# Sparse attention of a hybrid decoder: softmax sums from a 65th value column, selection by the value at the rank

### What does this kernel compute?

```python
def _dsa_attend(q, qi, wi, pos_q, k, v, ki, topk):          # topk = 256, 6 heads, 2 key heads, head size 64
    dots = jnp.einsum('nthd,nsd->ntsh', qi, ki) * IDX_DIM ** -0.5      # 8 index heads
    score = jnp.einsum('ntsh,nth->nts', jax.nn.relu(dots), wi) * IDX_HEADS ** -0.5
    score = jnp.where(admissible[None], score, -jnp.inf)
    _, sel = lax.top_k(score, topk)
    ...
    s = jnp.einsum('ntkgd,ntjkd->ntkgj', qg, kg) * HEAD_DIM ** -0.5
    s = jnp.where(sel_ok[:, :, None, None, :], s, -jnp.inf)
    p = jax.nn.softmax(s, axis=-1)
    return jnp.einsum('ntkgj,ntjkd->ntkgd', p, vg).reshape(N, T, B_Q)
```

### What was edited?

The value table gets a column of ones for each key head, so that the weighted sums carry the softmax sum as a 65th column; the reciprocal is taken from there, in the slot in which the head is copied out. The threshold search still counts and takes the eight largest of the rest; instead of replacing values in the row, it picks the one value at the wanted rank, and the bias compares the row with it. The test whether the slow search is needed now stands behind the pick. The trial counts aim one higher (252.5).

```diff
-        ikT, bkT, bv = sb("ikT", [P, SEQ]), sb("bkT", [P, SEQ]), sb("bv", [P, NT, P])
+        ikT, bkT, bv = sb("ikT", [P, SEQ]), sb("bkT", [P, SEQ]), sb("bv", [P, NT, P + 2])
...
             pool.memset(bq[:, :, :, :], 0.0).then_inc(cleared, 1)
+            for at in (0, P + 1):
+                pool.memset(bv[:, :, at:at + 1], 1.0).then_inc(ones_set, 1)
...
-                    mm = pe.matmul(OP[n % 2][:, 0:HD], PT[:, m % 2, b, :], bv[:, 4 * g + b, s * HD:(s + 1) * HD],
+                    mm = pe.matmul(OP[n % 2][:, 0:HD + 1], PT[:, m % 2, b, :],
+                                   bv[:, 4 * g + b, s * (HD + 1):(s + 1) * (HD + 1)],
...
                     act.wait_ge(max_ready, n + 1)
-                    if n >= 2:
-                        act.wait_ge(inv_ready, n - 1)
-                act.activation(S[:, n % 3, a:b], S[:, n % 3, a:b], ACT.Exp, scale=-1.0, bias=negm[:, p:p + 1],
-                               accum_out=lparts[:, p, big:big + 1]).then_inc(exp_done, 1)
+                act.activation(S[:, n % 3, a:b], S[:, n % 3, a:b], ACT.Exp, scale=-1.0, bias=negm[:, p:p + 1])\
+                    .then_inc(exp_done, 1)
...
             def out(n):
...
-                act.wait_ge(pv_done, first_chunk[n + 1])
                 act.wait_ge(inv_ready, n + 1)
...
             def inverse(n):
-                p, pieces = n % 2, first_exp[n + 1] - first_exp[n]
-                dve.wait_ge(exp_done, first_exp[n + 1])
-                dve.tensor_scalar(ljunk[:, 0:pieces], lparts[:, p, 0:pieces], 1.0, None, ALU.mult, ALU.add,
-                                  accum_out=lsum[:, p:p + 1]).then_inc(l_summed, 1)
+                p = n % 2
+                at = HD if n % HEADS // 3 else 0
+                dve.wait_ge(pv_done, first_chunk[n + 1])
                 if n >= 2:
                     dve.wait_ge(o_out, n - 1)
-                dve.wait_ge(l_summed, n + 1)
-                dve.reciprocal(linv[:, p:p + 1], lsum[:, p:p + 1]).then_inc(inv_ready, 1)
+                dve.reciprocal(linv[:, p:p + 1], OP[p][:, at:at + 1]).then_inc(inv_ready, 1)
...
                 if k == COUNTS - 1:
-                    link(dve.tensor_scalar(c(DEV), c(CNT), -AIM, None, ALU.add))
-                    link(dve.tensor_tensor(c(DEV), c(DEV), c(DEV), ALU.mult))
-                    link(dve.tensor_scalar(c(BAD), c(DEV), 16.0, None, ALU.is_gt))
-                    dve.sem_inc(asked, 1)
                     return
...
-                    dve.tensor_scalar(vals[:, :], signs[:, 8:16], c(CNT), -FAR, ALU.is_lt, ALU.mult)
+                    dve.tensor_scalar(vals[:, :], signs[:, 8:16], c(CNT), None, ALU.is_equal)
...
             def take(t):
-                L = P * (t + 1)
-                link(dve.tensor_tensor(vals[:, :], vals[:, :], top8[:, :], ALU.add))
-                link(dve.match_replace(Y[:, 0:L], vals[:, :], Y[:, 0:L], FAR))
+                link(dve.tensor_tensor_reduce(pick[:, :], vals[:, :], top8[:, :], 1.0, 0.0, ALU.mult, ALU.add, c(KTH)))
+                link(dve.tensor_scalar(pick[:, 0:7], top8[:, 0:7], c(KTH), None, ALU.is_gt, ALU.add, accum_out=c(RK)))
+                link(dve.tensor_scalar(c(BAD), c(RK), c(CNT), float(TOPK), ALU.add, ALU.not_equal))
+                dve.sem_inc(asked, 1)
...
-                link(dve.tensor_scalar(bias[:, 0:L], Y[:, 0:L], -2.9e38, NEG, ALU.is_gt, ALU.mult))
+                link(dve.tensor_scalar(bias[:, 0:L], X[:, t % 2, 0:L], c(KTH), NEG, ALU.is_le, ALU.mult))
...
-                    if g == 0 and n >= LOOK:
-                        inverse(n - LOOK)
...
+            for s, (n, g) in enumerate(in_order):
+                inverse_if_last(turned_at(s - 2))
+                if n < NH and g < n_chunks(tile_of(n)):
+                    biased(n, g)
...
```

More of the change, by code:

```diff
@@ L755, in _ @@
                     out(u)
-AIM, COUNTS, SLOW_ROUNDS = 251.5, 8, 24
+AIM, COUNTS, SLOW_ROUNDS = 252.5, 8, 24
 PIECE = 1024
@@ L857, in attend_sparse @@
         n = len(pieces(t))
-        first_step.append(first_step[-1] + 79 + SLOW_STEPS + (COUNTS + n if n > 1 else 0))
+        first_step.append(first_step[-1] + 77 + SLOW_STEPS + (COUNTS + n if n > 1 else 0))
     ring, ring_users = {}, []
@@ L897, in attend_sparse @@
         mc, mjunk, negm = sb("mc", [P, 2, 8]), sb("mjunk", [P, 2, 8]), sb("negm", [P, 2])
-        lparts, ljunk, lsum, linv = sb("lparts", [P, 2, 4]), sb("ljunk", [P, 4]), sb("lsum", [P, 2]), sb("linv", [P, 2])
+        linv = sb("linv", [P, 2])
         col = sb("col", [P, 72])
@@ L909, in attend_sparse @@
         OP = [ctx.enter_context(nc.psum_tensor(f"p_OP{i}", [P, 512], F32)) for i in range(2)]
-        const_in, cleared, passed = sem("const_in"), sem("cleared"), sem("passed")
+        const_in, cleared, ones_set, passed = sem("const_in"), sem("cleared"), sem("ones_set"), sem("passed")
         keys_in = [sem(f"keys_in{g}") for g in range(4)]
@@ L918, in attend_sparse @@
             sem(n) for n in ("s_ready", "relu_done", "idx_added", "s_biased", "max_ready"))
-        exp_done, l_summed, inv_ready, p_turned, pT_ready, pv_done, o_out = (
-            sem(n) for n in ("exp_done", "l_summed", "inv_ready", "p_turned", "pT_ready", "pv_done", "o_out"))
+        exp_done, inv_ready, p_turned, pT_ready, pv_done, o_out = (
+            sem(n) for n in ("exp_done", "inv_ready", "p_turned", "pT_ready", "pv_done", "o_out"))
         step, stats, asked, told, picked = (sem(n) for n in ("step", "stats", "asked", "told", "picked"))
@@ L953, in keys @@
                         .then_inc(keys_in[g], 16)
-                sp.dma_start(bv[:, 8 * g:8 * g + 8, :], outs["dsa_v"][rows, :].rearrange("(t p) c -> p t c", p=P))\
+                sp.dma_start(bv[:, 8 * g:8 * g + 8, 1:P + 1], outs["dsa_v"][rows, :].rearrange("(t p) c -> p t c", p=P))\
                     .then_inc(keys_in[g], 16)
@@ L1059, in _ @@
             pe.wait_ge(const_in, 128)
+            pe.wait_ge(ones_set, 2)
             pe.wait_ge(keys_in[0], KEYS_IN[0])
@@ L1128, in out @@
                     act.wait_ge(stored[t % 2], 16 * (t // 2))
-                act.wait_ge(pv_done, first_chunk[n + 1])
                 act.wait_ge(inv_ready, n + 1)
                 h = n % HEADS
-                act.activation(o[:, t % 2, h * HD:(h + 1) * HD], OP[p][:, 0:HD], ACT.Copy, scale=linv[:, p:p + 1])\
+                at = 0 if h // 3 else 1
+                act.activation(o[:, t % 2, h * HD:(h + 1) * HD], OP[p][:, at:at + HD], ACT.Copy,
+                               scale=linv[:, p:p + 1])\
                     .then_inc(o_out, 1)
@@ L1181, in inverse, with inverse_if_last @@
             def inverse(n):
-                p, pieces = n % 2, first_exp[n + 1] - first_exp[n]
-                dve.wait_ge(exp_done, first_exp[n + 1])
-                dve.tensor_scalar(ljunk[:, 0:pieces], lparts[:, p, 0:pieces], 1.0, None, ALU.mult, ALU.add,
-                                  accum_out=lsum[:, p:p + 1]).then_inc(l_summed, 1)
+                p = n % 2
+                at = HD if n % HEADS // 3 else 0
+                dve.wait_ge(pv_done, first_chunk[n + 1])
                 if n >= 2:
                     dve.wait_ge(o_out, n - 1)
-                dve.wait_ge(l_summed, n + 1)
-                dve.reciprocal(linv[:, p:p + 1], lsum[:, p:p + 1]).then_inc(inv_ready, 1)
+                dve.reciprocal(linv[:, p:p + 1], OP[p][:, at:at + 1]).then_inc(inv_ready, 1)
+            def inverse_if_last(at):
+                if at and at[1] == n_chunks(tile_of(at[0])) - 1:
+                    inverse(at[0])
             def add_index(t, k):
@@ L1369, in _ @@
             dve.wait_ge(passed, 1)
[L1370 to L1373, removed]
-                    if g == 0 and n >= LOOK:
-                        inverse(n - LOOK)
[L1376 to L1383, removed]
+            for s, (n, g) in enumerate(in_order):
+                inverse_if_last(turned_at(s - 2))
+                if n < NH and g < n_chunks(tile_of(n)):
+                    biased(n, g)
+                for t, k in index_share(n, g):
+                    add_index(t, k)
+                for i in parts_here(n, g):
+                    part(n // HEADS + 1, *i)
+                if ends_here(n, g):
+                    finish(n // HEADS + 1)
+                if (n, g) == slots[0][-1]:
+                    all_seen()
+            for s in range(len(in_order) - 2, len(in_order)):
+                inverse_if_last(turned_at(s))
 def attend_sampled(nc, ins, outs, scr):
@@ L2173, in shape_tables @@
     edge = -TIE * (SEQ + 1)
-    signs = np.tile(np.concatenate([[-1, 1, 1, -1, 3, 5, 0, 0], TOPK - np.arange(1, 9),
+    signs = np.tile(np.concatenate([[-1, 1, 1, -1, 3, 5, 0, 0], TOPK - np.arange(8),
                                     [0, 0, -edge, edge]]), (P, 1)).astype(f)
```

### What did one profiled run look like?

The page is one execution under the profiler, slowest core; times in us unless marked ns, Lnnn a source line. Parts: engine busy times, 40 slices in busy tenths (PEclk is TensorE's granted clock), DMA queues, the critical chain, the costliest instruction groups (busy, mean ns, idle before and its releaser), DMA issues. The chain is left out here.

```text
span 6384.5 us, 79818 instructions
## 1 busy us (share of the span) xinstructions
PE 5857.3 (92%) x25717; PEld 3530.6 (55%) x25717; DVE 3725.4 (58%) x10857; ACT 2855.0 (45%) x6064; POOL 91.9 (1%) x172
## 2 busy tenths in 40 slices
PE   9999999998999976778889999999999999997998
PEld 4555555555667654445555565566666667543443
DVE  2111111112655557888888888888888887163554
ACT  1222222222545554455565666666666665321332
POOL 0000000000000010000000000000000000000000
PEclk9999999999999998899999999999999999788999
DMA  3111111115000012110000000000000000213443
GB/s 139 57 46 57 46 57 54 49 55 161 30 28 33 30 48 77 36 36 29 21 13 7 12 7 13 7 7 7 7 7 10 6 3 4 101 54 120 146 157 117
DMA packets 221254, 301.93 MB, mean 47 GB/s; under 512 B 38098, under 2 KB 176914, under 8 KB 220754
## 3 DMA queue, kind: packets, MB, share of 16 engines
q1 hardware_dynamic: 208514, 256.79, 12.6%
q0 software_dynamic: 12368, 40.71, 1.7%
HBM read 189.92 MB, written 120.08 MB: 49 GB/s over the span
## 5 line engine op out<-in xcount | busy, mean ns | idle before, releaser
L429 PE MATMUL t_zp<-t_w,t_xT 128*128 128x456 f32 (+1 forms) x3696 | 1412.0, 541 | 6.7 <-DVE t_w L363 6.0
L1028 PE MATMUL p_SC<-p_ikT,p_iq 128*128 128x512 f32 (+3 forms) x2272 | 1103.0, 589 | 256.0 <-DVE p_mc L1172 253.7
L1055 PEld LDWEIGHTS p_OP<-p_bv,p_PT 128*128 128x128 f32 x6336 | 866.9, 198 | 387.0 <-issue 341.4
L429 PEld LDWEIGHTS t_zp<-t_w,t_xT 128*128 128x128 f32 x3696 | 695.9, 190 | 662.7 <-issue 654.7
L1104 ACT ACTIVATE p_relu<-p_SC 128x512 f32<-128x512 f32 (+3 forms) x1136 | 629.8, 564 | 613.2 <-PE p_SC L1028 506.2
L1019 PE MATMUL p_SC<-p_bkT,p_bq 128*128 128x512 f32 (+3 forms) x1728 | 851.3, 575 | 26.1 <-DVE p_mc L1172 26.0
L1028 PEld LDWEIGHTS p_SC<-p_ikT,p_iq 128*128 128x128 f32 x2272 | 419.3, 196 | 824.4 <-DVE p_mc L1172 468.4
L1055 PE MATMUL p_OP<-p_bv,p_PT 128*128 128x64 f32 x6336 | 832.4, 274 | 9.8 <-ACT p_PT L1095 9.7
L1095 ACT ACTIVATE p_PT<-p_TP 128x512 f32<-128x512 f32 (+3 forms) x864 | 485.1, 562 | 480.2 <-PE p_TP L1045 479.0
L1240 DVE TENSOR_SCALAR_CACHE_REDUCE p_Y<-p_X,p_col 128x1024 bf16<-128x1024 f32 (+7 forms) x624 | 686.3, 1104 | 1.5
L1205 DVE SCALAR_TENSOR_TENSOR p_X<-p_relu,p_iw,p_X 128x1024 f32<-128x1024 f32 (+7 forms) x546 | 608.1, 1114 | 89.4 <-ACT p_relu L1104 82.2
(11 more groups left out here) (245 smaller groups left out, 5443.0 us busy)
## 6 DMA issues: line engine op xcount, KB each, us to landing
scr_qkT<-t_qT SPq DMA_DIRECT2D x33, 960.0 KB, 3.7
scr_part<-w_o POOLq DMA_DIRECT2D x96, 198.0 KB, 2.2
f_part<-scr_part SPq DMA_DIRECT2D x32, 594.0 KB, 4.7
t_x<-in_x_prompt SPq DMA_DIRECT2D x32, 512.0 KB, 3.8
f_gate<-scr_gate SPq DMA_DIRECT2D x32, 512.0 KB, 7.5
f_x<-in_x_prompt SPq DMA_DIRECT2D x32, 512.0 KB, 3.5
out_y_p<-f_y POOLq DMA_DIRECT2D x32, 512.0 KB, 6.8
p_iq<-scr_qkT SPq DMA_DIRECT2D x120, 128.0 KB, 2.9
```

The lines of the kernel that those rows point to most:

```text
L429: mm = pe.matmul(bank(u, p, c)[:, 0:n], xT[:, p, k, :], w[:, k, a:a + n], start=(k == 0), stop=(k == KD - 1))
L1028: pe.matmul(bank(ring["I", t, k])[:, 0:w], iq[:, t % 2, h, :], ikT[:, 512 * c:512 * c + w], start=True, stop=True).then_inc(s_ready, 1)
L1055: mm = pe.matmul(OP[n % 2][:, 0:HD], PT[:, m % 2, b, :], bv[:, 4 * g + b, s * HD:(s + 1) * HD], start=(g == 0 and b == 0), stop=(last and ...
```

### What were the times without the change?

| | before |
|---|---|
| median of 3 runs | 6337.09 us (6336.35 to 6340.17) |
| profiled execution, its own time | 6386.15 us |
| profiled execution, span | 6384.5 us |
| busy over the span | PE 92%, weight loads 55%, VectorE 58%, ScalarE 45% |
| 3800 to 4100 us, in the sparse stage | PE 282.99, VectorE 260.52, ScalarE 185.64 of 300 us |
| 2500 to 2700 us, early tiles of it | PE 144.66, VectorE 165.30, ScalarE 92.13 of 200 us |

### What was expected?

TensorE was taken to bound the sparse stage, waiting almost only for VectorE, the second limit. 45 us (late tiles) + 24 (early) - 5 (column) - 15 (wait) gave about 50 us faster, 6287 us, between 6235 and 6330.

### Did it help?

The edit cost 4.8% of the run time.

The changed kernel takes 6636.49 us (median, 6634.31 to 6671.21) against 6336.72 us before: a ratio of 1.0485, 95% interval 1.0458 to 1.0512. It is about 300 us slower; the forecast was 50 us faster.

What follows compares the result with a forecast made beforehand.

Steps and rivals of the forecast that it cites:

- the moved test: VectorE's search: the rank's value costs a few column operations, about what the removed deviation test cost.
- a term that was too small: ScalarE's output copy waits for the later reciprocal before serving index scores: 0.5 us a tile, 15 us slower.
- the strongest way to the other side: ScalarE waits behind VectorE's counts, 0.7 us at each of 186 heads, 130 us: 6400 us; slower had chance 0.10.
- the replacement of the eight largest: VectorE is freed of its 74.3 us; TensorE waits 0.84 us behind it in a late tile.
- the early tiles: In 8 early tiles VectorE bounds the work; its freed time, about 3 us a tile, counts in full: 24 us.
- the late ones: In 22 late tiles about 2 us a tile of TensorE's waits can go, 45 us.
- The 65th column: On TensorE it lengthens 6,336 short matmuls: 12 us at the very most, about 5 us expected.

### Why was the prediction wrong?

The main cause is a path that the forecast did not look at. The change moves the aim of the trial counts (the number of values above the threshold that the search tries to hit) from 251.5 to 252.5, and with that two tiles out of 30 run the slow search of 24 rounds on VectorE, 126 us in one and about 170 us in the other, while TensorE and ScalarE stand still. With the aim alone put back the changed kernel took 6348.12 us instead of 6636.49, 288 us less; with the aim alone moved in the kernel before, the same two tiles ran the slow search and the time was 6631.12 us, where that kernel takes about 6340. The forecast's sum has no term for it: it priced the moved test by its column operations and did not ask what the test decides, since no slow search showed in the profile before. But whether it runs depends on the data and on where the eighth count ends, and one row of 128 is enough for a whole tile. A recomputation of the search in ordinary arithmetic, outside the chip, from the same inputs, ends in just those two tiles with one row each at 248, where 249 to 256 is taken; with the old aim no row misses that window or the one of the old test, 248 to 255. The counts on the chip were not read out, so the row and its 248 are argued; that the aim sends these tiles there is shown. The new aim is the middle of the new window and the old one is not, so that the old one misses no row is a fact of this prompt and no property of the aim.

The second fault is a term that was too small. The change takes the reciprocal of a head's softmax sum later, and ScalarE's output copy, which scales the finished head by it, must now wait for it. The forecast put that wait at 15 us in all (0.5 us a tile), and named as the strongest way to the other side that it might cost 0.7 us at every head. Moving the copy one slot later in ScalarE's order, with all work kept and the aim put back, took the time from 6348.12 to 6274.01 us. That is 74 us, or 0.39 us at each of 192 heads; ScalarE's wait for the reciprocal fell from 489.2 to 85.8 us. In the trace of the kernel before no wait of the copy for the reciprocal is listed. The forecast had weighed the wait by a tile, but it comes at every head. It costs time because the next exponentials and the index scores stand behind the copy in ScalarE's order. TensorE waited 56.3 us for exponentials with the copy in its place, 3.8 us with it one slot later, and 18.0 us before the change. VectorE waited 162.9, 114.8 and 82.2 us for index scores.

The Trainium skill says, in Trainium Architecture — The Big Picture, section Inside one NeuronCore, that the engines run in parallel and meet only at semaphores. The trace agrees: ScalarE's copy now meets VectorE's reciprocal just as it is made, where before it was ready about a head earlier, and that meeting is the 489.2 us.

What was right: VectorE is the engine that TensorE waits for most, and the replacement of the eight largest lay on that path. With only the value picked at the wanted rank in place of the replacement, and no slow search, the kernel took 6284.78 us against 6340.87 of the kernel before in the same rounds, 56 us less. For both parts the forecast had 69 us before its deductions for the column and the wait, 24 in the early tiles and 45 in the late ones. With the copy moved, which takes most of the wait away, the kernel was 67 us faster than before; its sparse stage was about 25 us shorter up to the end of the tenth tile and about 49 us behind it (by the tests at the tiles' ends, in one trace each). That the sizes agree so well is in part luck. The forecast reckoned with freed waits alone. Of the 74 us between these two traces 44 are idle time of TensorE in the sparse stage (from 311 to 267). The other 30 us came from TensorE's busy time, 2789 us before and 2759 us then, as the mean granted clock rose from 0.96 to 0.97; the forecast has no term for that. The 65th column was put at 5 us and is smaller still: eight instructions take 1.00 us with 64 columns and with 65, and all 6,336 together 832.4 and 834.9 us.

One thing stays open. The picked value alone gains 56 us. The softmax sums alone (the 65th column and the later reciprocal) lose 39 us, at 6380.02 us. Added up that is 17 us faster, and both together, with the aim put back, came out 7 us slower. The intervals (38 to 59 us faster, 32 to 53 us slower, 0 to 18 us slower) leave room for both to be true; whether the parts hinder each other was not tried.

### What carries over to other kernels?

A constant that steers a search is part of the running time: before moving it, count for how many rows of the real data the fast path would still end inside its window, since one row can send a tile into a fallback during which the other engines stand still. When a result is made later but its user is left where it was in an engine's program, that engine stops for all the work behind it; move the user as far back as the result moved. Weigh such a wait by how often it comes (here by the head, not by the tile), and look at what the waiting engine would have served next.

### What was not expected of the hardware?

Behind a slow search TensorE starts at the lower of its two clock levels (1.2 and 2.4 GHz). The granted clock in the 120 us of the first slow search, in which TensorE did nothing, was 0.51 of full speed; in the same stretch without the slow search it was 0.99. The pair of 512-column matmul instructions behind that wait took 2.08 us, where 1.02 us is usual. But a short standstill does the same: behind the 4.89 us at a tile's start such a pair took 2.07 us, at a granted clock of 0.50. So the two long standstills add little of this: TensorE's busy time in the sparse stage was 2789 us with the slow searches and 2783 us with the aim put back.
